# Decay factors of a gated delta rule: exponentials per group on ScalarE, or once for all tokens and spread by TensorE

## The diff under test

The exponential of the log decays, which the head already made for other uses (`egc`, 128 tokens x 16 chunks x 8 heads), is split in the head into three bf16 parts, transposed by PE and copied into rows 32 to 55 of `gcr`. In a group, `ex` now spreads these, DVE multiplies the queries with them straight from the bank (`qg`), and `mk` spreads the log decays into the bank and adds the mask. The step `eg` and its buffer are gone, `qg` has moved from POOL to DVE, and `mk` has two matmuls. `sel24` is loaded twice, for both row ranges. E keeps its place and the offsets behind it.

```diff
-            yield st("act", k("eg"), 0.6, k("ex"), *([("prep", G - 2, "qg")] if G >= 2 else []), table="exp")
-            yield st("pe", k("mk"), 0.22, k("eg"))
+            yield st("dve", k("qg"), 0.7, k("ex"), ("conv", u, "silu", 0), *old)
+            yield st("pe", k("mk"), 0.44, k("qg"))
             yield st("act", k("e"), 1.56, k("mk"), ("conv", u, "fac"), table="exp")
-            yield st("pool", k("qg"), 1.3, k("eg"), ("conv", u, "silu", 0), *old)
...
+                pe.wait_ge(d_g.sem, d_g.at(0, "elo"))
+                for c in range(16):
+                    ins = pe.transpose(out=(B[0], B[1])[c // 8][:, :].bitcast(BF16)[0:24, c % 8 * 128:(c % 8 + 1) * 128], in_=stk[:, c, :], identity=identb[:])
+                p_gt.up(ins, 0, "erows")
...
+                dve.wait_ge(a_g.sem, a_g.at(0, "egc"))
+                d_g.up(dve.tensor_copy(out=stk[:, :, 0:8], in_=eg3), 0, "ehi")
+                dve.wait_ge(d_g.sem, d_g.at(0, "ehi"))
+                d_g.up(dve.tensor_tensor(out=r13, in0=eg3, in1=stk[:, :, 0:8], op=ALU.subtract), 0, "er1")
+                dve.wait_ge(d_g.sem, d_g.at(0, "er1"))
+                d_g.up(dve.tensor_copy(out=stk[:, :, 8:16], in_=r13), 0, "emid")
...
+                d_g.up(dve.tensor_copy(out=stk[:, :, 16:24], in_=r23), 0, "elo")
+                dve.wait_ge(p_gt.sem, p_gt.at(0, "erows"))
+                for i in range(2):
+                    d_g.up(dve.tensor_copy(out=gcr[32:56, i * 1024:(i + 1) * 1024], in_=B[i][:, :].bitcast(BF16)[0:24, :]), 0, f"erows{i}")
...
-                            P.up(pe.matmul(out=X[:, :], lhsT=sel24[:, h * 128:(h + 1) * 128], rhs=gcr[:, g0:g0 + GW], start=True, stop=True), n, name)
+                            P.up(pe.matmul(out=X[:, :], lhsT=sel24[32:56, h * 128:(h + 1) * 128], rhs=gcr[32:56, g0:g0 + GW], start=True, stop=True), n, name)
                         elif name == "mk":
-                            pe.wait_ge(A.sem, A.at(n, "eg"))
-                            P.up(pe.matmul(out=X[:, :], lhsT=identb[:], rhs=maskb[:, :], start=False, stop=True, skip_group_check=True), n, name)
+                            pe.wait_ge(V.sem, V.at(n, "qg"))
+                            pe.matmul(out=X[:, :], lhsT=sel24[0:24, h * 128:(h + 1) * 128], rhs=gcr[0:24, g0:g0 + GW], start=True, stop=False)
+                            P.up(pe.matmul(out=X[:, :], lhsT=identb[:], rhs=maskb[:, :], start=False, stop=True), n, name)
...
-                        elif name == "eg":
-                            act.wait_ge(P.sem, P.at(n, "ex"))
-                            if n:
-                                act.wait_ge(g_p[s].sem, g_p[s].at(n - 1, "qg"))
-                            tables.need("exp")
-                            A.up(act.activation(out=z["EG"], in_=X[:, :], func=AF.Exp), n, "eg")
...
+                        elif name == "qg":
+                            dve.wait_ge(P.sem, P.at(n, "ex"))
+                            dve.wait_ge(a_c[0].sem, a_c[0].at(u, "silu"))
+                            if i >= 3:
+                                dve.wait_ge(p_s.sem, p_s.at((i - 3) * GC + GC - 1, "o"))
+                            V.up(dve.tensor_tensor(out=R["qg"], in0=ring[u % 3]["q"][:, g * GW:(g + 1) * GW], in1=X[:, :], op=ALU.mult), n, name)
```

More of the change, by code:

```diff
@@ L448, in build_nc @@
         mkb = sb("mkb", [128, 2, 6, 64], BF16); identb2 = sb("identb2", [128, 512], BF16); maskb = sb("maskb", [128, 512], BF16)
-        sel24 = sb("sel24", [24, 8 * 128], BF16); bm = sb("bm", [16, 128]); mean_b = sb("mean_b", [128, 128], BF16)
+        sel24 = sb("sel24", [56, 8 * 128], BF16); bm = sb("bm", [16, 128]); mean_b = sb("mean_b", [128, 128], BF16)
         epsc = sb("epsc", [128, 4])
@@ L459, in build_nc @@
         egc = sb("egc", [128, 128]); egl = sb("egl", [128, 128])
-        gcr = sb("gcr", [24, NP_], BF16); gb_s = sb("gb_s", [16, NS])
+        gcr = sb("gcr", [56, NP_], BF16); gb_s = sb("gb_s", [16, NS])
         gws_t = sb("gws", [128, 4096], BF16)
@@ L497, in build_nc @@
         gc3 = gl3[:, :, 0:8]
+        eg3 = egc[:].rearrange("p (c n) -> p c n", c=16)
         r13 = r1.rearrange("p (c n) -> p c n", c=16); r23 = r2.rearrange("p (c n) -> p c n", c=16)
@@ L520, in build_nc @@
         p_g = sem("p_g"); d_ab = count("d_ab", "x abs"); a_sp = count("a_sp", "exp ln"); d_sp = count("d_sp", "max g")
-        d_g = count("d_g", "scan tok hi r1 mid r2 lo tl gmc rows0 rows1 gs tb nbe")
+        d_g = count("d_g", "scan tok hi r1 mid r2 lo tl gmc rows0 rows1 ehi er1 emid er2 elo erows0 erows1 gs tb nbe")
         a_g = count("a_g", "egc egl bet eg")
-        p_gt = count("p_gt", "tok gl rows b g")
+        p_gt = count("p_gt", "tok gl rows erows b g")
         with nc.Block() as block:
@@ L573, in _ @@
                     g.dma_start(out=maskb[:, c * 128:(c + 1) * 128], in_=maskb_d).then_inc(s_mk[c], 16)
-                g.dma_start(out=sel24[:], in_=sel24_d).then_inc(s_mk[0], 16)
+                for r in (0, 32):
+                    g.dma_start(out=sel24[r:r + 24, :], in_=sel24_d).then_inc(s_mk[0], 16)
                 g.dma_start(out=mkb[:].rearrange("p t l n -> p (t l n)"), in_=mks_d).then_inc(s_mk[0], 16)
@@ L580, in _ @@
                 for c in range(4):
-                    g.wait_ge(s_mk[c], 16 if c else 48)
+                    g.wait_ge(s_mk[c], 16 if c else 64)
             @block.scalar
@@ L824, in _ @@
                 for i in range(2):
-                    d_g.up(dve.tensor_copy(out=gcr[:, i * 1024:(i + 1) * 1024], in_=B[i][:, :].bitcast(BF16)[0:24, :]), 0, f"rows{i}")
+                    d_g.up(dve.tensor_copy(out=gcr[0:24, i * 1024:(i + 1) * 1024], in_=B[i][:, :].bitcast(BF16)[0:24, :]), 0, f"rows{i}")
+                dve.wait_ge(a_g.sem, a_g.at(0, "egc"))
[4 more added lines that the diff above has]
+                d_g.up(dve.tensor_copy(out=stk[:, :, 8:16], in_=r13), 0, "emid")
+                dve.wait_ge(d_g.sem, d_g.at(0, "emid"))
+                d_g.up(dve.tensor_tensor(out=r23, in0=r13, in1=stk[:, :, 8:16], op=ALU.subtract), 0, "er2")
+                dve.wait_ge(d_g.sem, d_g.at(0, "er2"))
+                d_g.up(dve.tensor_copy(out=stk[:, :, 16:24], in_=r23), 0, "elo")
+                dve.wait_ge(p_gt.sem, p_gt.at(0, "erows"))
+                for i in range(2):
+                    d_g.up(dve.tensor_copy(out=gcr[32:56, i * 1024:(i + 1) * 1024], in_=B[i][:, :].bitcast(BF16)[0:24, :]), 0, f"erows{i}")
                 d_g.up(dve.tensor_copy(out=gb_s[:, :], in_=lg[:, NP_:TT]), 0, "gs")
@@ L860, in build_nc @@
             z = {n: ar.bf16(GW) for n in "Kg U D P".split()}
-            z.update(E=ar.f32(GW), EG=ar.f32(GW), X=B[2 + 2 * s], Y=B[3 + 2 * s])
+            z.update(E=ar.f32(2 * GW)[:, 0:GW], X=B[2 + 2 * s], Y=B[3 + 2 * s])
             z["Xb"] = z["X"][:, :].bitcast(BF16); z["Yb"] = z["Y"][:, :].bitcast(BF16)
@@ L920, in build_nc @@
         p_p = [count(f"p_p{s}", "trk trv ex mk kk kq pl0 dd0 " + " ".join(f"pl{l} dd{l}" for l in range(1, 7)) + " w") for s in range(2)]
-        a_p_ = [count(f"a_p{s}", "vs eg e " + " ".join(f"P{l}" for l in range(7)) + " T6 nw") for s in range(2)]
-        d_p = [count(f"d_p{s}", "kg kd u at " + " ".join(f"D{l} T{l}" for l in range(6))) for s in range(2)]
-        g_p = [count(f"g_p{s}", "iD iT qg") for s in range(2)]
+        a_p_ = [count(f"a_p{s}", "vs e " + " ".join(f"P{l}" for l in range(7)) + " T6 nw") for s in range(2)]
+        d_p = [count(f"d_p{s}", "kg kd qg u at " + " ".join(f"D{l} T{l}" for l in range(6))) for s in range(2)]
+        g_p = [count(f"g_p{s}", "iD iT") for s in range(2)]
         p_s = count("p_s", "vn upd o"); a_s = count("a_s", "y"); d_s = count("d_s", "S Sb")
@@ L1017, in _ @@
                                 sp.wait_ge(d_p[s].sem, d_p[s].at(NG * NH // 2 - 1, "at"))
-                                sp.wait_ge(g_p[s].sem, g_p[s].at(NG * NH // 2 - 1, "qg"))
+                                sp.wait_ge(d_p[s].sem, d_p[s].at(NG * NH // 2 - 1, "qg"))
                             sp.wait_ge(g_a.sem, g_a.at(15, "m0"))
@@ L1065, in load_out_b @@
                         g_.wait_ge(p_p[s].sem, p_p[s].at(G // 2, "kq"))
-                        g_.wait_ge(g_p[s].sem, g_p[s].at(G // 2, "qg"))
+                        g_.wait_ge(d_p[s].sem, d_p[s].at(G // 2, "qg"))
                     g_.dma_start(out=t_ring[1 + i], in_=wt3(w_out_b[i])).then_inc(s_wob[i], 16)
@@ L1240, in _ @@
                         s, n, r = i % 2, i // 2, i % 3
-                        if name == "init":
-                            if n:
[L1243 to L1252, removed]
+                        if n:
+                            g_.wait_ge(p_p[s].sem, p_p[s].at(n - 1, "w"))
+                        if i >= 3:
+                            g_.wait_ge(p_s.sem, p_s.at((i - 3) * GC + GC - 1, "o"))
+                        g_p[s].up(g_.tensor_copy(out=ZP[s]["D"], in_=identb2[:, :]), n, "iD")
+                        g_p[s].up(g_.tensor_copy(out=ZR[r]["DT"], in_=identb2[:, :]), n, "iT")
                     else:
```

(6 more changed lines are left out.)

## The program it belongs to

```python
gc = jnp.cumsum(g, axis=-1)                       # log decay, summed within a chunk
decay = jnp.exp(jnp.where(causal, gc[..., :, None] - gc[..., None, :], -jnp.inf))
a_mat = jnp.where(strict, jnp.einsum('bhncd,bhnsd->bhncs', kb, k) * decay, 0.0)
...
attn_qk = jnp.einsum('bhncd,bhnsd->bhncs', q, k) * decay
q_dec = q * jnp.exp(gc)[..., None]
...
o = jnp.einsum('bhcd,bhde->bhce', qd_c, S) + jnp.einsum('bhcs,bhse->bhce', aqk_c, v_new)
```

## Where the time went without the edit

| what | before |
|---|---|
| time, median of 3 (range) | 1411.51 us (1409.52 to 1412.98) |
| profiled execution: its time, span of the slowest core | 1414.63 us, 1409.7 us |
| spans of the 8 cores | 1403.8 to 1409.7 us |
| granted clock of PE, mean of a core | 0.908 to 0.913 |
| busy, share of the span: PE, DVE, ACT, POOL | 81%, 56%, 56%, 33% |
| PE before its first middle matmul (L1283) at 144.00 us | idle 5.37 us, released by its sequencer at the barrier (L525) |

### Its profile

How to read it: one execution, slowest core, us unless ns; L and a number is a source line. 1 busy time by engine, 2 the same in 40 slices (tenths; PEclk the granted TensorE clock), 3 DMA queues, 4 the chain that set the end, 5 groups by cost and what they waited for, 6 DMA issues and landing times. The chain is left out here.

```text
span 1409.7 us, 28857 instructions; the slowest of 8 cores (1403.8 to 1409.7 us)
## 1 busy us (share of the span) xinstructions
PE 1139.6 (81%) x8891; PEld 633.6 (45%) x9032; DVE 791.3 (56%) x1396; ACT 795.3 (56%) x1600; POOL 462.6 (33%) x746
## 2 busy tenths in 40 slices
PE   1355779888778888888898888889974699999997
PEld 1332345444444444554555545555642244444442
DVE  0355477676766685675866868778542112333334
ACT  1451476876987777777666657756552113333332
POOL 2000335244334244434562727554452110111110
PEclk9877999999988988998999989999885798999999
DMA  9940603103103102212312330213269811131114
GB/s 165 229 141 1 120 9 50 24 13 64 19 17 52 27 9 51 37 48 55 85 32 63 65 83 13 71 21 86 75 97 171 246 10 74 60 119 61 60 60 149
DMA packets 58914, 99.78 MB, mean 71 GB/s; under 512 B 12792, under 2 KB 38936, under 8 KB 55184
## 3 DMA queue, kind: packets, MB, share of 16 engines
q0 software_dynamic: 9456, 33.97, 15.6%
q1 hardware_dynamic: 49312, 63.98, 14.5%
HBM read 105.24 MB, written 27.11 MB: 94 GB/s over the span
## 5 line engine op out<-in xcount | busy, mean ns | idle before, releaser
L1283 PE MATMUL ps_B<-sb_hT,sb_wt 128*128 128x512 bf16 x976 | 266.9, 401 | 21.4 <-PEq L525 5.4
L1345 PE MATMUL ps_B<-sb_hT,sb_arena 128*128 128x512 bf16 x974 | 264.0, 395 | 19.3 <-ACT sb_arena L1519 4.3
L63 ACT ACT_TABLE_LOAD x162 | 207.8, 1283 | 72.1 <-PE ps_B L1846 24.9
L1639 DVE SCALAR_TENSOR_TENSOR sb_arena<-sb_arena,sb_vecs 128x1024 f32<-128x1024 f32 x144 | 206.7, 1437 | 28.2 <-POOL sb_arena L1098 24.6
L1589 ACT ACTIVATE sb_arena<-ps_B 128x256 bf16<-128x256 f32 x224 | 87.5, 396 | 113.7 <-PE ps_B L1392 112.7
L1846 PE MATMUL ps_B<-sb_hT,sb_arena 128*128 128x512 bf16 (+1 forms) x627 | 126.9, 342 | 26.6 <-PEq L1000 22.9
L1283 PEld LDWEIGHTS ps_B<-sb_hT,sb_wt 128*128 128x128 bf16 x1024 | 92.7, 101 | 111.9 <-issue 40.1
L1345 PEld LDWEIGHTS ps_B<-sb_hT,sb_arena 128*128 128x128 bf16 x1024 | 90.4, 100 | 98.4 <-issue 30.2
L1901 DVE TENSOR_TENSOR sb_arena<-ps_B,sb_arena 128x512 f32<-128x512 f32 (+1 forms) x66 | 44.8, 678 | 154.8 <-PE ps_B L1846 122.2
L1878 ACT ACTIVATE sb_arena<-ps_B 128x512 bf16<-128x512 f32 (+1 forms) x66 | 38.8, 587 | 129.0 <-PE ps_B L1846 128.8
L1697 DVE CAST_PREDICATED sb_arena<-sb_mkb,ps_B 128x256 bf16<-128x256 uint16 x160 | 69.0, 432 | 69.9 <-PE ps_B L1402 69.2
(11 more groups left out here) (278 smaller groups left out, 2262.0 us busy)
## 6 DMA issues: line engine op xcount, KB each, us to landing
sb_arena<-xp SPq DMA_DIRECT2D x8, 1024.0 KB, 34.9
sb_wt<-w_head POOLq DMA_DIRECT2D x8, 1024.0 KB, 11.0
sb_arena<-w_bra POOLq DMA_DIRECT2D x32, 256.0 KB, 5.3
S_s<-sb_arena SPq DMA_DIRECT2D x8, 1024.0 KB, 5.7
sb_arena<-xp SPq DMA_DIRECT2D x16, 512.0 KB, 4.0
y_p<-sb_arena SPq DMA_DIRECT2D x16, 512.0 KB, 2.9
sb_wt<-ada_w POOLq DMA_DIRECT2D x4, 1024.0 KB, 17.0
za_scratch<-sb_arena SPq DMA_DIRECT2D x32, 128.0 KB, 2.9
```

The lines of the kernel that those rows point to most:

```text
L63: self.act.preload_act_table_set(self.SETS[name])
L1283: ins = pe.matmul(out=B[0][:, :], lhsT=wt[:, k, j * 128:(j + 1) * 128], rhs=hT[:, k, t0:t0 + 512], start=(k == 0), stop=(k == 7))
L1345: ins = pe.matmul(out=B[1][:, :], lhsT=wA[:, j, k, :], rhs=hT[:, k, t0:t0 + 512], start=(k == 0), stop=(k == 7))
L1639: d_c[j].up(dve.scalar_tensor_tensor(out=acc, in0=pres[j][:, t:t + HW], scalar=vecs[:, V_CB + t * 24 + ch:V_CB + t * 24 + ch + 1], in1=acc ...
```

## A guess before measuring

It took the middle to be set by PE together with hand-overs between ACT, DVE and PE, no engine being full. From 1411.5 us, 8 less in the middle and 5 more in the head gave 1408.5 us, range 1395 to 1425.

## On the chip

Change in run time: +0.74%.

The changed kernel takes 1423.43 us (median of 20 runs, 1420.8 the lowest) against 1414.2 us for the kernel before in the same comparison; the ratio is 1.0074 (95% interval 1.0057 to 1.0091), so it is slower by about 10 us. The profiled execution took 1420.8 us, with a span of 1419.3 us on its slowest core.

A forecast was written before the change was run, and what follows sets the result against it.

The forecast's parts named there:

- The middle: about 8 us less.: Middle stage, about 144 to 1,090 us: ACT's gain and the shorter mask wait, against PE's and DVE's added work, save about 8 us.
- the shorter wait before the mask: Middle stage, before the mask matmul: a shorter wait should give another 4 us.
- The head: End of the head: a second split, transposes and bank copies cost about 5 us, in series, paid in full.
- The relief of ScalarE: Middle: ACT loses some 30 us (32 exponentials, 8 to 12 table loads); about a third counts as time, 10 to 12 us.
- PE's added matmuls: Middle: one more matmul of 0.38 us per group, 12 us at most; a quarter of PE's and DVE's work counts, 6 to 8 us.
- VectorE's added products: Middle: 32 products on DVE out of the bank, 0.68 us each, 22 us; a quarter counted, together with PE's work.
- The rival in the prediction: Middle: PE is the limit, 12 us of matmuls paid in full, ACT's relief worthless; 1428 us; slower by over 0.3%: 0.36.

## Afterwards

### Why the prediction was wrong

It forecast 1408.5 us, 3 us faster; the kernel became about 10 us slower. The step that failed is "The middle: about 8 us less." The middle came out 6.6 us longer. About half of the gap is a term that the sum did not have, PE's clock: PE's matmuls lost 7.6 us more to its lower level than in the old kernel (71.1 against 63.5 us, mean of 8 cores). The other half is in the sizes of the terms that it had. Of PE's 12 us of new matmuls a quarter was counted, 3 us, and PE's work at full clock grew by 5.8. The relief was put at 14 to 16 us (10 to 12 for ScalarE's time, 4 for the shorter wait before the mask), which leaves 9 to 11 after the quarter of VectorE's 22 us, and PE's idle time fell by 6.9 (129.4 to 122.5). So the main cause of the measured outcome is that 7.6 us of clock, 5.8 us of added work and 5.6 us in the head stand against 6.9 us of waiting saved. The tail, in which nothing was changed, was 4.4 us shorter in the one profiled execution.

- **The head, forecast at 5 us in full.** Right. Its second copy of split, transposes and bank copies took 5.1 us in the trace, the first projection matmul moved by 5.6 us (143.1 to 148.7, mean of 8 cores), and with the head's work alone added to the old kernel the ratio was 1.0051 (1.0037 to 1.0066), some 7 us. Taken out of the changed kernel it brought no time back (1.0071 of the old kernel in place of 1.0074): PE then paid 8.8 us more to the clock.
- **The relief of ScalarE, forecast at 10 to 12 us.** The loads were sized well (12 went, 8 to 12 were forecast), but the worth of the time was not. With the exponentials left out of the old kernel, its lists unchanged, PE's idle time fell by 1.8 us only, and the clock's price rose by 9.5 us: that kernel was slower, 1.0049 (1.0034 to 1.0064). What ScalarE gave back there, PE in the main spent waiting elsewhere, and at a lower clock after it: at one place it waited 2.08 us in place of 0.74 for VectorE, was busy 4.43 us of 8 in place of 5.63, and then ran at a granted clock of 0.57, so that four matmuls took 1.87 us in place of 1.02.
- **PE's added matmuls, at most 12 us of work, counted with VectorE's as 6 to 8** (a quarter of both, 34 us, would be 8.5). The 12 us hold as an upper bound, but a quarter of them was too little: issued a second time in the old kernel the matmuls cost 7.4 us, taken away from the change they saved 9.6, each time without the clock.
- **VectorE's added products (21.8 us) and the new lists** were not told apart. By the two prices above and the 2.4 us that leaving out the exponentials brought without the clock, the change's middle should be 5 to 7 us longer apart from the clock; it was 1.1 us shorter. So the new lists, the shorter way to the mask and POOL's relief together brought some 6 to 8 us net of VectorE's work. Part of the gain that the prediction hoped for was there, from another source, and PE's added work and the clock took it.
- **The rival in the prediction, that PE is the limit, the matmuls are paid in full and the relief buys nothing (1428 us),** had the right side and came near in its two terms: the matmuls cost 7.4 to 9.6 of 12 us, and ScalarE's relief alone bought 2.4 us. It, too, had no clock, and not the gain of the bullet above.

That the clock acts as a cause and is no mere companion is borne out by the cores of one kernel. On the six cores of each profile with every matmul on record, PE's work and its idle time differ little (standard deviations of at most 0.9 us), yet the middles differ by up to 12 us, and the clock's price with them: with the spreading matmul issued twice, a core with a price of 57.6 us has a middle of 931.4 us, and one with 70.1 has 943.3.

That leaving out ScalarE's exponentials lowers the clock is shown for one pair of kernels with equal lists (clock loss 76.1 to 87.4 us), where the mask matmul's wait and the data changed as well, and in all: the three kernels that keep these exponentials lose 72.8 to 77.9 us, the five without them 87.4 to 97.3. Other data are not needed for it, for the changed kernel computes with the right ones and loses 88.3; whether they add to it in that pair was not tested. Why the new falls come where they come was not followed beyond the one place, and no run held the clock up by itself.

The Trainium skill, "TensorE: Matmul & The Clock Gate", "What's actually happening", says that PE's clock has these two levels, that recent activity decides between them, and that the count runs freely and does not start anew with the kernel. This would make a middle begun some microseconds later meet other falls. No run here shows the count, and the two changes of the head's length at equal data (1.8 and 3.3 us more clock loss in the middle, one execution each) are too near to what executions of one kernel differ by (the whole kernel's clock loss has a standard deviation of 0.5 to 3 us) to show it.

### What to carry to other kernels

Where PE is near 85% busy at a mean clock of 0.9, price a change in three sums: the work that PE gains or sheds, the waiting that it gains or sheds, and what its matmuls lose to the lower clock; here the third was 64 us of a 930 us stage and moved by 8. Count the lost clock over PE's busy time alone: over the whole stage it was 76 us and moved by 12, a good third of which fell in idle time and cost nothing. Taking a few microseconds from another engine can make PE's idle time worse placed rather than smaller, and one more matmul can cost less than its length. Serial work at the end of a stage that all engines wait for was paid at its full length here (5 us for seven small operations and 16 transposes), so small chains there deserve the most care.

### What the runs showed of the hardware

PE's clock fell without any long pause. In the old kernel with ScalarE's exponentials left out, ahead of a fall at 573 us, its longest wait was 2.08 us and it was busy 4.43 us of the 8; in the old kernel itself, at the same work, it was busy 5.63 of the 8 and the clock stayed at 1.00. Here is a fall in the changed kernel, stretches of core 1 (length, busy us of PE, PEld, DVE, ACT and POOL, granted clock, DMA share, GB/s):

```profile
583.00:587.00 4.00, 1.34 (x19) 1.13 (x20) 0.87 (x5) 3.94 (x8) 0.00 (x0) 1.00 0.03 6
587.00:590.00 3.00, 2.11 (x17) 0.99 (x17) 1.24 (x4) 2.97 (x6) 0.00 (x0) 0.53 0.00 0
590.00:594.00 4.00, 4.00 (x17) 1.71 (x16) 0.57 (x2) 1.67 (x8) 1.93 (x10) 0.50 0.00 0
```

PE was busy 1.34 us of 4, in small products, while ACT was busy 3.94; then the clock fell to its lower level and stayed there through 4 us in which PE was busy all the time. The price of such a gap was paid after it, by the dense projection matmuls that follow: four of them took 1.90 us at 590.71 us and 1.02 us at 581.07 us, at the upper level.
